# Prompt attention with the keys on the partitions: maxima from a one-pass product, no transposes, float32 values

## The edit

`stage2` is rewritten; stage 1, 3 and 4 change where they hand over to it. All queries of a group (512) now lie on the free axis and 128 keys on the partitions. The row maximum, needed before the exponential, comes from an extra product of the high parts alone, queries on the partitions as before, up to 32 units ahead. It is reduced on VectorE, transposed into one row, and stored by a transfer as a 97th row of q against a row of -1 in k, so that the three-pass product gives scores less the maximum. ScalarE's exponential goes from PSUM straight to the probabilities, which already stand with keys on the partitions: no transposes and no parts. Values stay plain float32: 64 columns wide, even key tiles into PSUM partitions 0 to 63, odd ones into 64 to 127. The denominators are sums over key tiles, added up by VectorE, reduced over partitions by a product with ones, and carried through DRAM to stage 4, which transposes them and takes the reciprocal. q's rotary part is added before the split, so 96 rows are contracted and not 128. Values are no longer split; three buffers per operand take the place of two.

```diff
-        RING, LEAD, AHEAD, LATE, DELAY = 10, 8, 3, 4, 3
-        raw = sb("raw", [P, SEQ])
-        q2 = (keep["q2a"], sb("q2b", [P, 2, SEQ], F32R))
-        k2 = (keep["k2a"], sb("k2b", [P, 2, SEQ], F32R))
-        v2 = (keep["v2a"], sb("v2b", [P, NT, 2 * VDIM], F32R))
+        RING, BANKS, ACCS, LEAD, FIRST_LEAD, LATE = 20, 3, 6, 32, 14, 2
+        DIM = NOPE + ROPE
+
+
+        two = keep["big"][:, :, :].rearrange("p k n -> p (k n)").rearrange("p (s i n) -> p s i n", s=2, i=2)
+        q2 = (keep["q2a"][:, :, :], sb("q2b", [P, 2, SEQ], F32R)[:, :, :], two[:, 0, :, :])
...
+        vals = (v_pair[:, 0, :, :], v_pair[:, 1, :, :], v_own[:, :, :])
...
+        acc, acc_p = sb("acc2", [P, ACCS, GROUP]), sb("acc_p", [P, 2, GROUP])
+        mx, top, top_row = sb("mx", [P, 2, TILES, GROUPS]), sb("top", [P, 2, TILES]), sb("top_row", [TILES, 2, P], F32R)
...
+        order_of = [(0, 1, 2, 3) if h == 0 else (3, 2, 1, 0) for h in range(HEADS)]
+        groups = [(h, G) for h in range(HEADS) for G in order_of[h]]
+        units = [(g, kt) for g, (h, G) in enumerate(groups) for kt in range(TILES * (G + 1))]
...
+        def cut(g, kt):
+
+            return max(0, kt - TILES * groups[g][1]) * P
+
+
+        batches = [(g, k0, min(k0 + 8, TILES * (G + 1))) for g, (h, G) in enumerate(groups) for k0 in range(0, TILES * (G + 1), 8)]
...
+        maxima = [(g, t, c, min(GROUP, (t + 1) * P - c * GROUP), c == t // TILES)
+                  for g, (h, G) in enumerate(groups) for t in range(TILES * G, TILES * (G + 1)) for c in range(G + 1)]
...
+        steps, waiting, m, late = [], [], 0, []
+        for n in range(U):
+            goal = min(U, n + min(LEAD, FIRST_LEAD + n // 2))
+            while m < goal:
+                steps.append(("max", m))
+                m += 1
+                if m == max_end[maxima[m - 1][0]]:
+                    waiting.append((m + 2, n + 2, maxima[m - 1][0]))
+                while waiting and (m >= waiting[0][0] or n >= waiting[0][1]):
+                    steps.append(("row", waiting.pop(0)[2]))
+            while waiting and n >= waiting[0][1]:
+                steps.append(("row", waiting.pop(0)[2]))
+            steps.append(("score", n))
+            if n - LATE in batch_after:
+                steps.append(("value", batch_after[n - LATE]))
+            if n % HU == 10 and n > HU:
+                steps.append(("den", n // HU - 1))
+        steps += [("value", b) for n, b in batch_after.items() if n + LATE >= U]
+        steps.append(("den", HEADS - 1))
...
+                def rotated(h):
+
+                    if h > 1:
+                        pool.wait_ge(s["lo"], 2 * (h - 1))
+                    pool.wait_ge(s["raw_q"], 16 * h)
+                    pool.wait_ge(s["raw_r"], 16 * h)
+                    pool.tensor_tensor(rq[NOPE:DIM, :], rq[NOPE:DIM, :], rk[NOPE:DIM, :], ALU.add).then_inc(s["rot"], 1)
+                    pool.wait_ge(s["rot"], h)
+
+                def split(h, part):
+
+                    pool.wait_ge(s["hi"], 4 * (h - 1) + 2 * part + 2)
+                    if part == 0:
+                        pool.wait_ge(s["rot"], h)
+                        pool.tensor_tensor(q2[h % 3][0:DIM, 1, :], rq[0:DIM, :], f32(q2[h % 3][0:DIM, 0, :]), ALU.subtract).then_inc(s["lo"], 1)
+                    else:
+                        pool.tensor_tensor(k2[h % 3][0:NOPE, 1, :], rk[0:NOPE, :], f32(k2[h % 3][0:NOPE, 0, :]), ALU.subtract).then_inc(s["lo"], 1)
...
+                def bank(step):
+
+                    k = bank_job[step]
+                    if k >= BANKS:
+                        if kinds[k - BANKS] == "max":
+                            pe.wait_ge(s["max_out"], k - BANKS + 1 - by_act[k - BANKS])
+                        else:
+                            pe.wait_ge(s["act_out"], by_act[k - BANKS])
+                    return mb[k % BANKS]
+
+                def maximum(m):
+                    g, t, c, w, diagonal = maxima[m]
+                    h, G = groups[g]
+                    if h == 0:
+                        pe.wait_ge(s["first_hi"], 2 * G + 2)
+                    elif m == max_end[4 * h - 1]:
+                        pe.wait_ge(s["hi"], 4 * h)
+                        if h < 3:
+                            pe.wait_ge(rope_ld[h - 1], 16)
+                    out = bank(("max", m))[:, 0:w]
+                    ins = pe.matmul(out, q2[h % 3][0:DIM, 0, t * P:(t + 1) * P], k2[h % 3][0:DIM, 0, c * GROUP:c * GROUP + w], start=True, stop=not diagonal)
+                    if diagonal:
...
+                        ins = pe.matmul(out[:, w - P:w], ident_b[:, :], mask_b[:, :], start=False, stop=True)
...
+                def row(g):
+
+                    out = bank(("row", g))
+                    pe.wait_ge(s["top"], g + 1)
+                    pe.transpose(out[0:TILES, 0:P], top[:, g % 2, :], ident[:, :]).then_inc(s["bank"], 1)
...
+                    out = sc[n % BANKS][:, q0:GROUP]
+                    keys, rows = slice(kt * P, (kt + 1) * P), slice(G * GROUP + q0, (G + 1) * GROUP)
+                    diagonal = kt >= TILES * G
+                    pe.matmul(out, k2[h % 3][0:DIM + 1, 0, keys], q2[h % 3][0:DIM + 1, 0, rows], start=True, stop=False)
+                    pe.matmul(out, k2[h % 3][0:DIM, 1, keys], q2[h % 3][0:DIM, 0, rows], start=False, stop=False)
+                    ins = pe.matmul(out, k2[h % 3][0:DIM, 0, keys], q2[h % 3][0:DIM, 1, rows], start=False, stop=not diagonal)
+                    if diagonal:
+                        ins = pe.matmul(out[:, 0:P], mask_b[:, :], ident_b[:, :], start=False, stop=True)
+                    ins.then_inc(s["score"], 1)
+
+                def values(b):
+
+                    g, k0, k1 = batches[b]
+                    h, G = groups[g]
+                    pe.wait_ge(s["exp"], start_of[g] + k1)
+                    if k0 == 0:
+                        if g > 1:
+                            pe.wait_ge(s["ost"], g - 1)
+                        if g % GROUPS == 0:
+                            pe.wait_ge(v_ld[v_slot(h)], 16 * v_count(h))
+                    top_kt = TILES * (G + 1) - 1
+                    for kt in range(k0, k1):
+                        q0, r = cut(g, kt), kt % 2 * VDIM
+                        ins = pe.matmul(pv[g % 2][r:r + VDIM, q0:GROUP], vals[v_slot(h)][:, kt, :], prob[:, (start_of[g] + kt) % RING, q0:GROUP],
+                                        start=(kt < 2), stop=(kt >= top_kt - 1))
+                    ins.then_inc(s["value"], 1)
+
...
+                    for gi, G in enumerate(order_of[h]):
+                        ins = pe.matmul(out[G * ROPE:(G + 1) * ROPE, :], ones[:, :], acc[:, (4 * h + gi) % ACCS, :], start=True, stop=True)
...
+                    act.activation(prob[:, n % RING, q0:GROUP], sc[n % BANKS][:, q0:GROUP], ACT.Exp).then_inc(s["exp"], 1)
...
+                    act.activation(top_row[:, g % 2, :], mb[k % BANKS][0:TILES, 0:P], ACT.Copy).then_inc(s["act_out"], 1)
+                    act.wait_ge(s["act_out"], by_act[k])
+                    act.dma_start(f32(q2[h % 3][DIM:DIM + 1, 0, G * GROUP:(G + 1) * GROUP]), f32(top_row[:, g % 2, :])).then_inc(row_ld[g % GROUPS], 16)
...
+                    act.activation(den[:, :], mb[k % BANKS][:, :], ACT.Copy).then_inc(s["act_out"], 1)
+                    act.wait_ge(s["act_out"], by_act[k])
+                    act.dma_start(den_rows[h * GROUPS:(h + 1) * GROUPS, :], den[0:P:ROPE, :]).then_inc(s["den_out"], 16)
...
+                def maximum(m):
+                    g, t, c, w, _ = maxima[m]
+                    k = bank_job[("max", m)]
+                    dve.wait_ge(s["bank"], k + 1)
+                    dve.reduce_max(mx[:, g % 2, t % TILES, c:c + 1], mb[k % BANKS][:, 0:w], AXX).then_inc(s["max_out"], 1)
+
+                def tops(g):
+
+                    G = groups[g][1]
+                    dve.wait_ge(s["max_out"], max_end[g])
+                    if g > 1:
+                        dve.wait_ge(s["bank"], bank_job[("row", g - 2)] + 1)
+                    dve.reduce_max(top[:, g % 2, :], mx[:, g % 2, :, 0:G + 1], AXX).then_inc(s["top"], 1)
+
+                def add(n):
+
+                    g, kt = units[n]
+                    h, G = groups[g]
+                    q0 = cut(g, kt)
+                    count, held = d_adds[n]
+                    dve.wait_ge(s["exp"], n + 1)
+                    if held[0] == start_of[g]:
+                        if g >= ACCS:
+                            dve.wait_ge(s["bank"], bank_job[("den", (g - ACCS) // GROUPS)] + 1)
+                    else:
+                        dve.wait_ge(s["add_d"], count - 1)
+                    out, new = acc[:, g % ACCS, q0:GROUP], prob[:, n % RING, q0:GROUP]
+                    if kt == 0:
+                        dve.tensor_copy(out, new).then_inc(s["add_d"], 1)
+                    else:
+                        old = prob[:, held[0] % RING, :] if len(held) > 1 else out
```

(97 more changed lines are left out.)

449 lines of the change are left out of this document (189 added, 260 removed).

## What the kernel has to compute

```python
def mla_scores(q_abs, q_rope, ckv, krope):
    s = (jnp.einsum('bqhr,bkr->bhqk', q_abs, ckv, preferred_element_type=jnp.float32)
         + jnp.einsum('bqhd,bkd->bhqk', q_rope, krope, preferred_element_type=jnp.float32))
    return s * ATT_SCALE

    def block(args):          # 128 queries at a time, all 2048 keys
        qa_b, qr_b, qp_b = args
        s = mla_scores(qa_b, qr_b, ckv, krope)
        s = jnp.where(pos[None, :] <= qp_b[:, None], s, -jnp.inf)
        p = jax.nn.softmax(s, axis=-1).astype(ckv.dtype)
        return jnp.einsum('bhqk,bkr->bqhr', p, ckv)

    o_att = jnp.einsum('blhr,rhd->blhd', o_lat, p['w_uv']).reshape(B, L, ATT_W)
```

## Baseline

| what | value |
| --- | --- |
| time, median of 3 runs | 1345.03 us (1344.38 to 1346.73) |
| the profiled execution: span | 1341.0 us |
| busy, share of the span: PE | 1262.6 us, 94% |
| DVE | 798.3 us, 60% |
| ACT | 616.0 us, 46% |
| POOL | 469.3 us, 35% |
| first, last start of a score product (L1690) | 404.8, 865.7 us |
| L1821 DVE, scores out and maximum, x320 | 193.0 us, 603 ns each |
| L1830 DVE, low part of the transposed block, x320 | 193.9 us, 607 ns each |
| L1754 ACT, exponentials, x192 | 171.7 us, 894 ns each |
| L1764 ACT, high part of the transposed block, x320 | 168.4 us, 531 ns each |

### Its profile

The page is one execution under the profiler, slowest core; times in us unless marked ns, Lnnn a source line. Parts: engine busy times, 40 slices in busy tenths (PEclk is TensorE's granted clock), DMA queues, the critical chain, the costliest instruction groups (busy, mean ns, idle before and its releaser), DMA issues. The chain is left out here.

```text
span 1341.0 us, 21141 instructions
## 1 busy us (share of the span) xinstructions
PE 1262.6 (94%) x7426; PEld 1043.1 (78%) x7426; DVE 798.3 (60%) x1735; ACT 616.0 (46%) x1259; POOL 469.3 (35%) x408
## 2 busy tenths in 40 slices
PE   6997999989957999999999999988899999999998
PEld 5775877868736888888888888865688888888875
DVE  3577976867827888988888888844231312222122
ACT  6523333352127777877777777734331212212121
POOL 5436246172520541624415240049322222222112
PEclk9997999999977999999999999989899999999999
DMA  8457144250160333313232232573463232313121
GB/s 276 136 35 244 33 121 155 75 201 16 63 204 34 70 85 90 75 54 103 54 90 55 74 70 44 178 205 99 143 186 103 74 115 64 126 63 125 48 83 41
DMA packets 140479, 137.77 MB, mean 103 GB/s; under 512 B 55381, under 2 KB 110646, under 8 KB 138902
## 3 DMA queue, kind: packets, MB, share of 16 engines
q1 hardware_dynamic: 133238, 112.19, 28.9%
q0 software_dynamic: 4784, 15.71, 4.1%
q10 hardware_dynamic: 2352, 8.52, 2.1%
HBM read 100.15 MB, written 46.71 MB: 110 GB/s over the span
## 5 line engine op out<-in xcount | busy, mean ns | idle before, releaser
L1764 ACT ACTIVATE pT<-tp 128x512 fp32r<-128x512 f32 (+2 forms) x320 | 168.4, 531 | 106.6 <-PE tp L1703 97.7
L1821 DVE TENSOR_SCALAR_CACHE_REDUCE prob<-sc 128x512 f32<-128x512 f32 (+2 forms) x320 | 193.0, 603 | 32.2 <-PE sc L1695 17.6
L1830 DVE TENSOR_TENSOR big<-tp,pT 128x512 fp32r<-128x512 f32 (+2 forms) x320 | 193.9, 607 | 26.9 <-ACT pT L1764 26.5
L2484 PE MATMUL m<-w_gate,q2a 128*128 128x512 f32 x768 | 179.9, 394 | 4.0 <-POOLq L2460 4.0
L2655 DVE SCALAR_TENSOR_TENSOR shared<-m,rq,g_post 128x512 f32<-128x512 f32 x32 | 22.6, 747 | 253.4 <-POOL rq L2454 253.4
L1703 PE MATMUL tp<-ident,prob 128*128 128x128 f32 x1088 | 171.7, 273 | 1.1 <-DVE big L1830 1.1
L1754 ACT ACTIVATE prob<-prob,nm 128x1024 f32<-128x1024 f32 (+2 forms) x192 | 171.7, 894 | 1.2 <-DVE nm L1824 0.7
L2484 PEld LDWEIGHTS m<-w_gate,q2a 128*128 128x128 f32 x768 | 144.1, 189 | 33.5 <-POOLq L2460 4.1
L1000 DVE SCALAR_TENSOR_TENSOR acc<-aT,cols,acc 128x512 f32<-128x512 f32 x232 | 163.0, 752 | 8.5 <-DVE yn L1080 0.7
L1703 PEld LDWEIGHTS tp<-ident,prob 128*128 128x128 f32 x1088 | 128.7, 141 | 25.1 <-issue 1.7
L1690 PE MATMUL sc<-k2a,q2a 128*128 128x512 f32 (+2 forms) x480 | 134.7, 395 | 11.3 <-DVE k2a L1811 9.5
(11 more groups left out here) (324 smaller groups left out, 2226.7 us busy)
## 6 DMA issues: line engine op xcount, KB each, us to landing
xraw<-in_xT SPq DMA_DIRECT2D x17, 512.0 KB, 3.9
LAT<-in_cache_ckv SPq DMA_DIRECT2D x128, 64.0 KB, 2.1
k2a<-Y SPq DMA_DIRECT2D x16, 512.0 KB, 4.9
shared<-in_x SPq DMA_DIRECT2D x16, 512.0 KB, 4.2
out_y<-shared SPq DMA_DIRECT2D x16, 512.0 KB, 2.9
xtok<-in_x ACTq DMA_DIRECT2D x14, 512.0 KB, 5.1
raw<-QT SPq DMA_DIRECT2D x7, 1024.0 KB, 5.2
xT<-in_xT POOLq DMA_DIRECT2D x16, 256.0 KB, 4.8
```

Source lines behind the costliest of these rows:

```text
L1764: act.activation(pT[0][:, 4 * c:4 * c + w // P, (t % 4) * P:(t % 4 + 1) * P], tp[n % NTP][:, 0:w].rearrange("p (k q) -> p k q", q=P), ACT. ...
L1821: dve.tensor_scalar(prob[:, slot[m % J], 0:w], sc[b][:, 0:w], -1.0, None, ALU.mult, ALU.min, accum_out=top).then_inc(sc_free[b], 1)
L1830: dve.tensor_tensor(cut(1), tp[n % NTP][:, 0:w].rearrange("p (k q) -> p k q", q=P), f32(cut(0)), ALU.subtract)\
L2484: last = pe.matmul(out, w(pw_, k), x(px, k), start=(k == 0 and q == 0), stop=(k == n - 1 and q == 2))
```

## Expected

TensorE was taken to bound the attention, busy 57.85 of 58.00 us a head. Its terms summed to 54.7 against 56 us; with fewer switches, 1.5 to 2.5 us a head, 12 to 20 in all: 1330 us, range 1302 to 1358.

## Timing with the edit

The kernel now needs 4.3% more time.

The kernel after takes 1402.3 us (1398.57 to 1404.4), the kernel before on the same chip 1344.7 us: a ratio of 1.0429, with a 95% interval of 1.0409 to 1.0449. The forecast was 1330 us. The profiled execution spans 1396.8 us.

The account below looks back on a forecast made before the run.

Parts of the forecast that it names:

- VectorE keeps two passes per chunk, so about 49 us a head, still under TensorE: Prompt attention: VectorE does maximum and sum instead of copy and low part, about 49 us a head, below TensorE's time.
- The strongest way to a slower kernel: VectorE, feeding three maximum banks in strict order, makes TensorE wait: 60 us a head, 1361 us; slower overall had 0.25.
- TensorE's work per head after the change: Attention head: scores 27 us, masks 2, maxima 8.7, values 15 to 16, denominators and transposed maxima 1.7; sum 54.7 us.
- The sum for the kernel before: Attention head before: scores about 27 us, 136 transposes 12.2, 144 value products 16, with 16 masks 56 us.
- the forecast 1.5 to 2.5 us: Gain per attention head, including perhaps a microsecond from fewer switches; 12 to 20 us in all.
- The further microsecond: TensorE in attention: fewer switches between transposes and scores may give another microsecond a head.
- A few microseconds either way: Stage start gains a maximum, transpose, copy and store chain before the first score; end gains a denominator store.

## Review

### Why the prediction was wrong

The kernel after took 1402.3 us where 1330 was forecast, 57.6 us more than before and not 15 less. The main cause: VectorE's new sums read two SBUF operands, and such an operation stands still as long as GpSimd works on SBUF operands. GpSimd's two splits of 5 us stood back to back in five heads, VectorE could not empty the three PSUM banks of the maxima behind the held sums, TensorE idled 4.5 us, and in four of the five its clock was at half for about 10 us from the middle of the idle time on (6.8 us in the other). With GpSimd's operations cut into pieces of 512 columns, and nothing else changed, the kernel took 1350.4 us.

*"VectorE keeps two passes per chunk, so about 49 us a head, still under TensorE": this is the step that failed.* It counted passes and not where their operands lie. Before, both passes had an operand in PSUM, the scores in one and the transposed probabilities in the other, and GpSimd's operations of 4.6 us beside them cost nothing: the low-part subtraction never took over 0.69 us. After, the maximum reads PSUM and the sum reads SBUF twice. In one head 21 full sums took 25.7 us, and 14.3 us with GpSimd's operations left out, while the maxima took 19.8 us both times. An operation of 16 columns, put into the kernel before after every job, took up to 3.8 us and cost that kernel 83 us. VectorE's work of its own was 43.6 us a head; the other 11 of its 54.9 busy us were this wait, since a held operation counts as busy. One held sum alone cost nothing: TensorE was busy for 6.0 of 6.0 us around a sum of 4.59 us. Two, one soon after the other, cost 4.5 us. "SBUF — State Buffer" in the Trainium skill, section "SBUF: two separate sides", calls the port pair that VectorE and GpSimd share an exclusive lock held for the whole instruction, for VectorE operations with two SBUF inputs or in a two-port mode, which a float32 copy from SBUF to SBUF enters. The trace agrees in all three points: the sum with two SBUF inputs (up to 4.9 us) and the SBUF copy (up to 3.79 us) are held, the operation with a PSUM input (0.69 us at most) is not.

*The wait's price was mis-sized even where it was named.* The strongest way to a slower kernel was put at 60 us a head, by VectorE making TensorE wait. It was 64.5 us. The idle time of 4.5 us was seen in five heads of this kernel; each time the granted clock was 0.5 for 6.8 to 10.2 us. In the longer stretches 7.8 us of that were busy time, so the low clock cost up to 3.9 us more. With GpSimd's operations left out from the second head on a head took 55.4 us at clock 1.00. Five heads at 64.5 - 55.4 = 9.1 us are 45.5 us, and 1402.3 - 45.5 = 1356.8; that kernel took 1355.2 us. A denser float32 load as the cause of the lower clock is excluded, as the load was the same there. "TensorE: Matmul & The Clock Gate" in the Trainium skill, Part 1, describes two clock levels that follow how busy the array has recently been. The trace agrees on the two levels and on the fall after idle time.

*TensorE's work per head after the change: nearly right.* The forecast added up 27 us of three-pass scores, 8.7 us of maximum products, 15 to 16 us of float32 value products in two column halves, and masks, denominators and rows, 54.7 us together. With GpSimd's operations left out a head took 55.4 us, in the best version 56.0 us. By the distances from one start to the next in a head of that version: scores 26.8 us, maxima 10.0 us, values 16.3 us. The sum for the kernel before was less good. It came to 56 us, but its own terms give more: 144 value products at 0.12 us are 17.3 us and not 16, and the masks stand in it with under 1 us and in the other sum with 2. Measured the same way, scores took 26.7 us, values 18.2 us and transposes 11.9 us, and a steady head 57.6 us (464.3 to 809.6 us for six). The sums were too low by 1.6 and 1.3 us, and so their difference came out near the measured 1.6 us a head, inside the forecast 1.5 to 2.5 us; that is in part luck. The further microsecond that the forecast gave to fewer switches between transposes and scores is shown by no run.

*"A few microseconds either way" for the start was wrong too.* A first head of 89.6 us against 59.5, and 15.5 us from the stage's first product to the first score, where before there were none. Against this stands the end, where the last head, to its last value product, took 49 us and not 68. Part was again GpSimd: ScalarE waited for its addition for the next head before it copied the first row of maxima; beginning that work two units later took 9 us off the kernel after (1393.4 us). Part was load on VectorE: from its first score on the first head takes 58 maxima, as the lead grows from 14 to 32 units, where a steady head takes 40, and VectorE makes the low parts of the first operands besides. With pieces and the later start the kernel stood at 1345.5 us, a ratio of 1.0013 to before. Leaving most of the first head's sums out gave 1333.6 us, a ratio of 0.9933. Giving 26 of its sums to GpSimd, with nothing left out and the later splits moved by 14 units, gave 1333.4 us, a ratio of 0.9914.

*So the gain that was forecast exists.* It is 1.6 us in a steady head and 12 us in all (1333.4 us against 1345.5 for the kernel before on the same chip, where 15 were forecast), but only with the schedule changed in four places: GpSimd's pieces, the later start, the shared sums, and the later splits. That version's first head takes 66.1 us, 10 more than a steady one. Its granted clock was 0.87, which is 17 us at half, worth up to 8.6 us; no run separates this from the chain of maximum, row and transfer and from the extra maxima. Nor was it shown why a steady head took 56.7 to 58.3 us with all sums on GpSimd and the splits on VectorE; 1.7 us of the longer ones are a stretch of 3.4 us at half clock.

### What to carry to other kernels

Before work moves to VectorE, look at where its operands lie and what GpSimd does meanwhile: an operation with two SBUF inputs, or a copy from SBUF to SBUF, waited here for the rest of GpSimd's running operation, and the profile shows the wait as VectorE's own duration, so compare the mean with the median of one form. If the two must share, cut GpSimd's operations into pieces; 512 columns took a few lines here and gave 52 us, and 256 columns gave no more. Price a stall of TensorE with the half-clock stretch that comes with it, but count the idle part of that stretch once, and price a pipeline's first round by itself: with a look-ahead that grows to 32 units it carried 58 maxima here where a steady head carries 40, and the last head was 19 us shorter than before.

### What the runs showed of the hardware that was not expected

- VectorE beside GpSimd: an addition over 16 columns with both inputs in SBUF took 0.165 us as a median and up to 3.76 us beside a GpSimd operation of 4.55 us; a copy of 16 columns up to 3.79 us; a subtraction of 512 columns with one input in PSUM 0.68 us throughout.
- A VectorE operation got in between two GpSimd operations that follow each other without a gap: with pieces of 512 columns the sums took 1.17 us and not 4.4. GpSimd's operations took longer for it, 19.7 us a head and not 15.0.
- TensorE's clock: with 4.5 us idle the granted clock was 0.5 for 6.8 to 10.2 us, though TensorE was busy again for most of them. It also fell without a long wait: with the maxima at most 24 units ahead TensorE was busy for 1.27 of 2.5 us, no single wait was over 0.82 us, and the clock was 0.50 for the next 6.8 us.
- Two float32 products on the two 64-column halves of the array overlap: 16 records over 512 columns took 3.6 us, 0.22 us each, where a full-width record took 0.45 us.
